# A mixture-of-experts block: the first 14 gathers of the combining stage are issued inside the experts' stage, and the last three weight copies change engine

## The chip, the cores and the metric

One core of a Trainium2 chip runs the whole program. The metric is the device time of one execution in microseconds (us), lower being better. The engines are named as in the profile: PE (TensorE: matmuls), DVE (VectorE), ACT (ScalarE), POOL (GpSimd) and SP (SyncE, which here only starts transfers). Every engine has its own instruction stream and works it off in order; the streams wait for each other on semaphores. Memory traffic goes through 16 DMA engines that all streams share.

## The reference

A hybrid block (four sequence mixers, then a mixture of experts) is computed on 1024 tokens of 1024 floats. Only its end matters here:

```python
def moe_ffn(t, router_w, router_bias, w_gate, w_up, w_down, sh_gate, sh_up, sh_down):
    scores = jax.nn.sigmoid((t @ router_w).astype(jnp.float32))
    _, idx = lax.top_k(scores + router_bias.astype(jnp.float32), TOP_K)
    ...
    y = lax.map(expert_block, (buf_tok.reshape(n_blocks, MOE_BLOCK), blk_exp))
    y = y.reshape(-1, d).astype(jnp.float32) * buf_w[:, None]
    routed = jnp.zeros((n_tok, d), jnp.float32).at[buf_tok].add(y)
    shared = swiglu(t, sh_gate, sh_up, sh_down).astype(jnp.float32)
    return (routed + shared).astype(t.dtype)
```

The output is `rms_norm(x + gf_x * moe_ffn(h_x), final_norm_g)`. `TOP_K` is 8 of 64 experts, `wts` are the chosen scores, normed, and `expert_block` is a gated product (gate, up, down) of 128 rows with one expert's weights. So each token's output needs 8 rows, each made by another expert, wherever in the list of expert rows they stand.

## The kernel before

The program is a row of phases. Each phase has its own semaphores and ends with a barrier of all engines (L136); nothing of the next phase begins earlier. Four phases matter.

**`shared_and_route`** picks the experts, gives every (token, choice) pair a place in the list of expert rows (`DST`, 8 tiles of tokens by 8 choices) and writes small tables for the next phase. `LAST` (called `END` in `experts`) has two numbers for each of the 64 experts: up to which block its weights are copied, and up to which they are read. DVE makes these tables in one long dependent chain. SP stores eight tiles (`rows_before_experts`, L3017) and the shared expert's hidden rows (L3020).

**`experts`** (L3217) works through `NBLK` = 80 blocks of 128 rows, the most that any routing can need. A block has four groups of 32 rows, each group of one expert. From the reference's inputs 286 groups are filled, so blocks 0 to 71 hold rows and blocks 72 to 79 hold none that is ever read; they are computed all the same. Per block: POOL gathers 128 token rows (`gather`, L3368) and copies the down weights of three of the four groups into a scratch area (`copy_down`, L3378: three copies of 128x2048 floats); PE turns the rows (`turn`), multiplies by gate and up weights (`hidden`), turns the product (`fold`) and multiplies by the down weights (`widen`, L3448 and L3451); DVE and ACT copy the gate and up weights, move results out of PSUM and store 512 KB of rows to `expert_rows` in DRAM (`store`, L3495, L3498, L3565). PE's order in a step is `hidden` of the next block, `widen` of this one, `fold` of the next. `widen(b)` waits for `copy_down(b)`, which itself waits for `widen(b-1)`, because there is one scratch area. In the loop POOL has this order: three copies, one gather, three copies, one gather. The phase ends when ACT sees its last two stores landed (L3542).

**`combine`** (L3616) works through 8 tiles of 128 tokens. POOL issues 64 gathers (L3651), eight for each tile: each takes, for 128 tokens, one expert row of 4 KB from `expert_rows`. There are 16 buffers, so the rows of tile t overwrite those of tile t-2:

```python
                if t >= 2 and s == 0:
                    pool.wait_ge(first, t - 1)
                if t >= 2 and 0 < s < BY_DVE:
                    pool.wait_ge(used, (t - 2) * (BY_DVE - 1) + s)
                if t >= 2 and s == BY_DVE:
                    pool.wait_ge(summed, t - 1)
```

Row 0 of a tile is weighted by ACT (L3698), rows 1 to 3 are added by DVE (L3725, three instructions), rows 4 to 7 by PE, as products with diagonal matrices of weights (L3678) that ACT has made (L3689), on top of the shared expert's product (L3671). DVE then adds PE's sum (L3733), applies the gate (L3736) and the residual (L3737); ACT squares it (L3711). After every second tile DVE works out two norms (L3742, L111 to L116) and scales two output tiles (L3747), which SP stores. PE's sum of tile t is called sum(t) in what follows. DVE's order is rows 1 to 3 of tile t, the wait for sum(t), L3733 to L3737, and after even tiles the norms of the two tiles before. DVE's very first wait is for the final gain, 512 KB that SP loads when the phase begins (L3657).

**`block_kernel`** lays all tiles out in one array of SBUF, `arena`, one behind the other. The weight rings of `experts`, `WGU` and `WD`, and everything else in the last phases begin behind `LAST`.

Of the kernel before, what the change touches and what calls it, by code (L numbers as in the profile page):

```python
# [5 lines left out]
I32 = mybir.dt.int32  # L6
# [25 lines left out]
DRING = 5  # L32
BIG = 1e30
# [2930 lines left out]
def shared_and_route(nc, k, ctx, cr, HT, router_w, router_b, wg, wu, X1, base_dram, hid_dram, DST, WK, TAB, LAST,  # L2964
                     IDX):
# [5 lines left out]
    st = sem("base_stored")  # L2971
# [15 lines left out]
    den = cr.take(XT)  # L2987
# [11 lines left out]
    with nc.Block() as block:  # L2999
# [10 lines left out]
        @block.sync  # L3010
        def _(sp):
            sp.dma_start(RW, kc(router_w[0])).then_inc(r_in, 16)
            sp.dma_start(RB, router_b[0:1, :].to_broadcast([P, NE])).then_inc(b_in, 16)
            sp.dma_start(WG, kc(wg[0])).then_inc(gu_in, 16)
            sp.dma_start(WU, kc(wu[0])).then_inc(gu_in, 16)
            for t in range(XT):
                sp.dma_start(base_dram[t * P:(t + 1) * P, :], X1[:, t]).then_inc(st, 16)  # L3017
            for f in range(2):
                sp.wait_ge(hid, 2 * f + 2)
                sp.dma_start(hid_dram[:, f * SEQ:(f + 1) * SEQ], HID[:, f]).then_inc(hid_st, 16)  # L3020
            sp.wait_ge(st, 16 * XT)
            sp.wait_ge(hid_st, 32)
# [70 lines left out]
        def _(dve):  # L3093
# [98 lines left out]
            nc.vector.tensor_copy(LAST[0:1, NE:], SEL[0:1, 0])  # L3192
# [24 lines left out]
def experts(nc, k, ctx, cr, wg, wu, wd, xn_dram, y_dram, TAB, END, IDX, base_dram, hid_dram, sh_down):  # L3217
# [14 lines left out]
    dcopy = sem("downs_copied")  # L3232
# [12 lines left out]
    tiles += [gates_of(NE - 2)[:, h * D:(h + 1) * D] for h in range(2)]  # L3245
    HS, WS = gates_of(NE - 3)[:, 0:2 * SEQ], gates_of(NE - 3)[:, 2 * SEQ:2 * SEQ + 2 * D]
# [30 lines left out]
    with nc.Block() as block:  # L3277
# [86 lines left out]
        @block.gpsimd  # L3364
        def _(pool):
            def gather(b):
                hold(pool, idx, b.n + 1)
                nc.gpsimd.indirect_dma_start(  # L3368
                    out=G[:, b.q], out_offset=None, in_=xn_dram,
                    in_offset=bass.IndirectOffsetOnAxis(ap=ID[:, b.q], axis=0)).then_inc(g_in[b.q], 16)  # L3370

            def copy_down(b, n=1):
                slots = [down_slot_of(pool, b, u) for u in range(SUB - 1)]
                hold(pool, down_arrived, count_of(pool, b, SUB - 2))
                if n:
                    hold(pool, dn, b.n + 1)
                for u in range(SUB - 1):
                    last = nc.gpsimd.tensor_copy(down_copy(u), down_of(slots[u]))  # L3378
                last.then_inc(dcopy, 1)

            for n in range(4):
                gather(Turn.at(n))
            copy_down(Turn.at(0), 0)
            gather(Turn.at(4))
            with pool.Fori(0, TRIPS - 2) as t:
                for off in range(2):
                    copy_down(Turn(t, off + 1))
                    gather(Turn(t, off + 5))
            for n in range(NBLK - 6, NBLK - 1):
                copy_down(Turn.at(n + 1))  # L3390
                if n + 5 < NBLK:
                    gather(Turn.at(n + 5))

        @block.tensor
        def _(pe):
# [41 lines left out]
            def widen(b):  # L3437
                slot = down_slot_of(pe, b, SUB - 1)
                hold(pe, down_arrived, count_of(pe, b, SUB - 1))
                hold(pe, dcopy, b.n + 1)  # L3440
# [36 lines left out]
            widen(Turn.at(NBLK - 1))  # L3477

        @block.scalar
        def _(act):  # L3480
# [65 lines left out]
        def _(dve):  # L3546
# [62 lines left out]
            for n in range(NBLK - 4, NBLK - 1):  # L3609
                step(*(Turn.at(n + d) if n + d < NBLK else None for d in (0, 1, 2, 3, 5)))  # L3610
            store(Turn.at(NBLK - 1))

    return others, gates_of(NE - 1), tiles, HS, WS


def combine(nc, k, ctx, late, arena, DST, WK, y_dram, final_g, out):  # L3616

    others, slot, X1, HS, WS = late
# [6 lines left out]
    g_in, gain_in = [sem(f"rows_{n}") for n in range(NB)], sem("gain")  # L3625
# [4 lines left out]
    G = cr.take(NB, D)  # L3630
# [9 lines left out]
    with nc.Block() as block:  # L3640
        @block.gpsimd
        def _(pool):
            for n in range(XT * TOPK):
# [5 lines left out]
                if t >= 2 and s == BY_DVE:  # L3649
                    pool.wait_ge(summed, t - 1)  # L3650
                nc.gpsimd.indirect_dma_start(  # L3651
                    out=G[:, n % NB], out_offset=None, in_=y_dram,
# [12 lines left out]
        def _(pe):  # L3665
            for t in range(XT):
# [7 lines left out]
                for i in range(BY_PE):  # L3674
                    n = t * TOPK + BY_DVE + i
                    pe.wait_ge(g_in[n % NB], 16 * (n // NB + 1))
                    for h in range(2):
                        last = nc.tensor.matmul(ps[2 * (t % 2) + h][:, :], DG[:, t % 2, i],  # L3678
                                                G[:, n % NB, h * 512:(h + 1) * 512],
# [4 lines left out]
        def _(act):  # L3684
# [8 lines left out]
            def first_row(t):  # L3693
                n = t * TOPK
                act.wait_ge(g_in[n % NB], 16 * (n // NB + 1))
                if t >= 2:
                    act.wait_ge(mix, t - 1)
                nc.scalar.activation(ACC[:, t % 2], G[:, n % NB], ACT.Identity, scale=WK[:, t, 0:1]).then_inc(first, 1)  # L3698
# [15 lines left out]
        def _(dve):  # L3714
            chain = Chain(dve, vch)

            def weighted(t):
                A = ACC[:, t % 2]
                dve.wait_ge(first, t + 1)
                for s in range(1, BY_DVE):  # L3720
# [4 lines left out]
                    nc.vector.scalar_tensor_tensor(A, G[:, n % NB], w, A, ALU.mult, ALU.add).then_inc(used, 1)  # L3725
# [35 lines left out]
def block_kernel(nc, io, out):  # L3761
    ctx = ExitStack()
    with ctx:
# [45 lines left out]
        LAST = small.take(2 * NE).bitcast(I32)  # L3809
# [9 lines left out]
        with Phase(nc) as c:  # L3819
            shared_and_route(nc, k, c, at(small.at), HT, io["router_w"], io["router_bias"], io["sh_w_gate"],  # L3820
                             io["sh_w_up"], X1, base_dram, hid_dram, DST, WK, TAB, LAST, IDX)
        with Phase(nc) as c:
            late = experts(nc, k, c, at(rest), io["exp_w_gate"], io["exp_w_up"], io["exp_w_down"], xn_dram, yb_dram, TAB, LAST, IDX,
                           base_dram, hid_dram, io["sh_w_down"])
        with Phase(nc) as c:
            combine(nc, k, c, late, arena, DST, WK, yb_dram, io["final_norm_g"], out)
# [25 lines left out]
```

## Time and profile before

| what | us |
|---|---|
| median of 3 runs | 2627.65 |
| lowest, highest run | 2626.98, 2632.11 |
| the profiled execution | 2632.72 |
| its span, first to last instruction | 2631.0 |

The profiled execution lies 5.07 us above the median and just above the highest run; 1.72 us of it lie outside the span. Of the span PE is busy 93%, DVE 57%, ACT 37% and POOL 32%, but these are averages over all phases: the mixers until about 1440 us, the routing until 1525, the experts until 2513, the combining until 2631.

### The profile page before, as it was taken

What the parts mean: (1) busy time and instruction counts of PE and PEld (TensorE: products, weight loads), DVE (VectorE), ACT (ScalarE), POOL (GpSimd) and SP (SyncE); (2) the same over time, 40 slices, a digit from 0 to 9 for tenths busy, and PEclk for the clock granted to TensorE, in tenths of its full rate; (3) what the DMA queues carried; (4) which work ended last, traced back from release to release, by engine and by line L of the source; (5) the groups of instructions that cost most, each with busy time, mean ns of one, the idle gap of its engine ahead of it and who ended that gap; (6) DMA issues with size and microseconds to landing.
All of it is one profiled execution on the core that took longest, in us unless ns stands there. A gap on an engine that the chain in (4) does not pass through costs nothing. (4 is left out here: it accounts for less than half of the span.)

```text
span 2631.0 us, 72401 instructions
## 1 busy us (share of the span) xinstructions
PE 2436.1 (93%) x27309; PEld 1318.4 (50%) x27310; DVE 1506.8 (57%) x2601; ACT 967.0 (37%) x1642; POOL 829.4 (32%) x655
## 2 busy tenths in 40 slices
PE   4998999999799898999897978999999999999976
PEld 2446448645699555999543433333333333333332
DVE  3106456764578424666543855666666666666547
ACT  3513116312322123333111134555555555555421
POOL 1000000000454000211000035566666666666563
PEclk9999999999999999999898989999999999999988
DMA  6101312130000200000222178989989898693187
GB/s 238 38 0 53 115 47 68 50 112 1 13 4 4 56 12 1 4 4 4 102 88 99 69 290 299 341 340 371 357 311 365 321 336 325 245 335 121 67 311 285
DMA packets 106808, 408.10 MB, mean 155 GB/s; under 512 B 20889, under 2 KB 34923, under 8 KB 81516
## 3 DMA queue, kind: packets, MB, share of 16 engines
q1 hardware_dynamic: 74348, 287.71, 30.1%
q0 software_dynamic: 20736, 75.51, 7.5%
q10 hardware_dynamic: 11520, 41.95, 4.0%
q8 instruction: 154, 2.52, 0.4%
q14 instruction: 50, 0.41, 0.0%
HBM read 346.40 MB, written 58.72 MB: 154 GB/s over the span
## 5 line engine op out<-in xcount | busy, mean ns | idle before, releaser
L3417 PE MATMUL bank<-arena 128*32 x1280 | 569.5, 598 | 8.6 <-SPq L68 6.3
L3419 PE MATMUL bank<-arena 128*32 128x512 f32 x3840 | 570.6, 598 | 0.0
L3378 POOL COPY arena<-arena 128x2048 f32 x240 | 448.8, 1903 | 332.4 <-PE bank L3451 319.3
L3417 PEld LDWEIGHTS bank<-arena 128*32 128x32 f32 x1280 | 135.0, 110 | 358.4 <-issue 349.5
L3448 PE MATMUL bank<-arena 128*32 x640 | 289.1, 594 | 5.5 <-POOL arena L3378 5.5
L3451 PE MATMUL bank<-arena 128*32 128x512 f32 x1920 | 290.1, 594 | 0.0
L3572 DVE COPY arena<-arena 128x2048 f32 x80 | 135.8, 1698 | 204.0 <-PE bank L3419 187.2
L3509 ACT COPY arena<-arena 128x2048 f32 x80 | 152.0, 1900 | 172.7 <-PE bank L3419 142.2
L3368 POOL DMA_INDIRECT arena<-normed_rows,arena x80 | 164.5, 2056 | 120.4 <-DVE arena L3556 108.5
L1313 PE MATMUL bank<-arena 64*64 64x64 f32 x4480 | 164.8, 219 | 12.6 <-DVE arena L1385 5.4
L3448 PEld LDWEIGHTS bank<-arena 128*32 128x32 f32 x640 | 70.4, 110 | 197.7 <-issue 197.3
L1313 PEld LDWEIGHTS bank<-arena 64*64 64x64 f32 x4480 | 150.1, 135 | 18.2 <-DVE arena L1385 6.5
L3515 ACT COPY arena<-arena 128x2048 f32 x80 | 151.9, 1899 | 0.0
L3419 PEld LDWEIGHTS bank<-arena 128*32 128x32 f32 x3840 | 150.9, 110 | 0.0
L3550 DVE TENSOR_SCALAR arena<-bank,arena 128x128 f32<-128x128 f32 x320 | 109.4, 404 | 40.8 <-PE bank L3402 40.8
L1554 PE MATMUL bank<-arena 128*128 128x512 f32 (+1 forms) x320 | 131.8, 568 | 0.0
L516 PE MATMUL bank<-arena 128*128 128x512 f32 (+1 forms) x320 | 127.3, 552 | 0.0
L3484 ACT ACTIVATE arena<-bank,arena 128x128 f32<-128x128 f32 x320 | 120.9, 465 | 3.8 <-PE bank L3402 3.8
L2551 POOL TENSOR_TENSOR arena<-arena 128x512 f32<-128x512 f32 x10 | 12.8, 1284 | 345.7 <-DVE arena L2617 231.5
L1432 DVE SCALAR_TENSOR_TENSOR arena<-arena 128x945 f32<-128x945 f32 (+2 forms) x96 | 113.8, 1220 | 1.7
L2799 PE MATMUL bank<-arena 128*128 128x512 f32 x256 | 113.5, 600 | 0.0
L1385 DVE TENSOR_TENSOR arena<-arena,bank 128x512 f32<-128x512 f32 x100 | 68.5, 685 | 68.8 <-PE bank L1313 68.2
(558 smaller groups left out, 4330.2 us busy)
## 6 DMA issues: line engine op xcount, KB each, us to landing
arena<-in_exp_w_gate_dram SPq DMA_DIRECT2D x64, 1024.0 KB, 5.9
arena<-in_exp_w_up_dram SPq DMA_DIRECT2D x64, 1024.0 KB, 8.9
arena<-in_exp_w_down_dram SPq DMA_DIRECT2D x64, 1024.0 KB, 9.9
expert_rows<-arena ACTq DMA_DIRECT2D x80, 512.0 KB, 8.9
arena<-in_w_mod_dram SPq DMA_DIRECT2D x32, 512.0 KB, 4.5
arena<-in_x_dram SPq DMA_DIRECT2D x16, 512.0 KB, 7.1
arena<-in_w_mod_dram SPq DMA_DIRECT2D x8, 1024.0 KB, 18.4
arena<-in_w_in_dram SPq DMA_DIRECT2D x4, 1536.0 KB, 10.2
```

The lines of the kernel that those rows point to most:

```text
L516: last = nc.tensor.matmul(k.ps[p % 4][:, 0:width], k.hT[:, c, t * P:(t + 1) * P], W[g][:, c, ws], start=(c == 0), stop=(c == KC - 1))
L1313: last = self.nc.tensor.matmul(self.banks[bank][r, x * HD:(x + 1) * HD], lhsT[r, x], rhs[r, x], start=True, stop=True)
L1554: last = nc.tensor.matmul(k.ps[p % 4][:, 0:w], W[m // 3 % 2][:, c, (m % 3) * P:(m % 3 + 1) * P], k.hT[:, c, a:a + w], start=(c == 0), stop ...
L3368: nc.gpsimd.indirect_dma_start(out=G[:, b.q], out_offset=None, in_=xn_dram, in_offset=bass.IndirectOffsetOnAxis(ap=ID[:, b.q], axis=0)).th ...
L3378: last = nc.gpsimd.tensor_copy(down_copy(u), down_of(slots[u]))
L3417: nc.tensor.matmul(out(SUB - 1), XTT[:, b.q, c, rows(SUB - 1)], W[:, :, c], start=first, stop=end)
L3419: last = nc.tensor.matmul(out(u), XTT[:, b.q, c, rows(u)], WC[:, u, :, c], start=first, stop=end)
L3448: nc.tensor.matmul(ps[6 + half][rows(SUB - 1), :], HT[:, b.q, f, rows(SUB - 1)], W[:, f, c], start=(f == 0), stop=(f == 1))
L3451: last = nc.tensor.matmul(ps[6 + half][rows(u), :], HT[:, b.q, f, rows(u)], WDC[:, u, f, c], start=(f == 0), stop=(f == 1))
L3509: nc.scalar.copy(copy_of(2, LOW), part_of(slot, LOW)).then_inc(lo_a, 1)
L3515: nc.scalar.copy(copy_of(2, HIGH), part_of(slot, HIGH)).then_inc(hi_a, 1)
L3572: nc.vector.tensor_copy(copy_of(0, LOW), part_of(slots[0], LOW))
```

## The change

The routing stage makes one more number (`half_nb`): how far each of the two store semaphores must count before all blocks with rows are stored. It also stores something into the last four blocks of `expert_rows` (`UNSTORED`), four more transfers of 512 KB on SP. In `experts` POOL leaves out `copy_down` of the last block; instead it waits for the stores of all blocks with rows and issues gathers 0 to 13 of the combining. Their buffers are places that the experts no longer use: the token-row buffers (free once all rows are turned), a down slot and half a gate slot of expert 62, and the scratch area of the gate weights (free once PE has done `hidden` of block 79, which is what `up` at 81 says). DVE copies two of the last block's three down weights and ACT the third, each behind its work for block 78. `combine` then issues gathers 14 to 63 and finds the first rows through semaphores that live across both phases. `LAST` grows by two words, so everything behind it in `arena` moves by 8 bytes.

```diff
@@ shared_and_route
+            for t in range(NBLK - UNSTORED, NBLK):
+                sp.dma_start(y_dram[t * P:(t + 1) * P, :], X1[:, 0]).then_inc(filled, 16)
             for f in range(2):
                 sp.wait_ge(hid, 2 * f + 2)
...
-            nc.vector.tensor_copy(LAST[0:1, NE:], SEL[0:1, 0])
+            nc.vector.tensor_copy(LAST[0:1, NE:2 * NE], SEL[0:1, 0])
+            chain(TS(half_nb, up_to[:, NE - 1:NE], 0.5, 0.25, ALU.mult, ALU.add))
+            rounded(half_nb)
+            chain(TS(half_nb, half_nb, 16.0, 16.0, ALU.mult, ALU.add))
+            chain(nc.vector.tensor_copy(LAST[0:1, 2 * NE:2 * NE + 1], half_nb[0:1]))
             gated(3)
             hot_rows(HOT, XT)
@@ experts
+    room = [downs_of(NE - 2)[:, h * D:(h + 1) * D] for h in range(2)]
+    room += [gates_of(NE - 2)[:, h * D:(h + 1) * D] for h in (2, 3)]
+    later = Carve(cr.arena, others)
+    later = [later.take(D) for _ in range(2 * TOPK - len(room))]
+    row_bufs = later[0:2] + room + later[2:]
...
-            for n in range(NBLK - 6, NBLK - 1):
+            for n in range(NBLK - 6, NBLK - 2):
                 copy_down(Turn.at(n + 1))
                 if n + 5 < NBLK:
                     gather(Turn.at(n + 5))
+            def gather_back(n):
+                nc.gpsimd.indirect_dma_start(
+                    out=row_bufs[n], out_offset=None, in_=y_dram,
+                    in_offset=bass.IndirectOffsetOnAxis(ap=DST[:, n // TOPK, n % TOPK:n % TOPK + 1], axis=0)).then_inc(
+                        rows_in[n], 16)
...
+            hold(pool, st[0], stored)
+            hold(pool, st[1], stored)
+            pool.wait_ge(turned, NBLK)
+            for n in range(2):
+                gather_back(n)
+            hold(pool, dcopy, copied)
+            hold(pool, dn, read)
+            for n in range(2, 4):
+                gather_back(n)
+            hold(pool, hi_d, copied)
+            hold(pool, hi_a, copied)
+            hold(pool, up, read)
+            for n in range(4, 6):
+                gather_back(n)
+            pool.wait_ge(up, NBLK + 1)
+            for n in range(6, AHEAD):
+                gather_back(n)
...
+                if last_block:
+                    pe.wait_ge(last_d, 1)
+                    pe.wait_ge(last_a, 1)
+                    pe.sem_inc(dcopy, 1)
...
+            slot = down_slot_of(act, Turn.at(NBLK - 1), 2)
+            hold(act, down_arrived, count_of(act, Turn.at(NBLK - 1), 2))
+            act.wait_ge(dn, NBLK)
+            nc.scalar.copy(down_copy(2), down_of(slot)).then_inc(last_a, 1)
             store(Turn.at(NBLK - 1))
...
+            dve.wait_ge(dn, NBLK)
+            nc.vector.tensor_copy(down_copy(0), down_of(slots[0]))
+            nc.vector.tensor_copy(down_copy(1), down_of(slots[1])).then_inc(last_d, 1)
             store(Turn.at(NBLK - 1))
@@ combine
-            for n in range(XT * TOPK):
+            for n in range(AHEAD, XT * TOPK):
@@ block_kernel
-        LAST = small.take(2 * NE).bitcast(I32)
+        LAST = small.take(2 * NE + 2).bitcast(I32)
```

POOL's stream at the end of `experts` and through `combine`, before: the last copy of the last block's down weights, the end of the phase, and the 64 gathers (`TENSOR_LOAD` reads one number of a table into a register).

```order
L3378 ISA
L3378 COPY arena<-arena 128x2048
L3277 UNCONDITIONAL_BRANCH
L135 ISA
L3641 UNCONDITIONAL_BRANCH
L3651 DMA arena<-expert_rows,arena 128x1024 x64
```

The same place in the changed program, which begins behind the copies of block 78.

```order
L3413 TENSOR_LOAD arena
L3413 ISA x2
L3414 TENSOR_LOAD arena
L3414 ISA x2
L3415 TENSOR_LOAD arena
L3415 ISA x2
L3408 DMA arena<-expert_rows,arena 128x1024 x14
L3290 UNCONDITIONAL_BRANCH
L136 ISA
L3694 UNCONDITIONAL_BRANCH
L3704 DMA arena<-expert_rows,arena 128x1024 x50
```

The three copies of block 79 and their four loads are gone from POOL, and 14 of the 64 gathers stand ahead of the phase's end, behind three loads.

DVE's stream in the changed program, between its stores of block 78 and of block 79 (L3614, the last row here), from the second of three loads on; before, the two stores follow each other at once:

```order
L3275 TENSOR_LOAD arena
L3275 ISA x2
L3272 TENSOR_LOAD arena
L3272 ISA x2
L3663 ISA
L3663 COPY arena<-arena 128x2048
L3664 ISA
L3664 COPY arena<-arena 128x2048
L3614 COPY arena<-bank 128x512
```

Two copies of 128x2048 floats with three loads ahead of them now stand between the two stores; ACT has one such copy with two loads, behind its move of block 79's turned product and ahead of its store of block 79.

## Rows read from the trace of the kernel before

**Rows 1.** Busy time by stretch: length, PE, PEld, DVE, ACT, POOL, clock, DMA share, GB/s.
```profile
2534.00:2594.00 60.00, 56.43 (x131) 24.27 (x130) 50.24 (x68) 19.16 (x39) 45.97 (x47) 1.00 1.02 409
2494.00:2511.00 17.00, 8.88 (x66) 2.27 (x58) 1.80 (x3) 1.93 (x4) 5.57 (x3) 0.90 0.13 53
2380.00:2420.00 40.00, 40.00 (x364) 14.84 (x360) 25.32 (x40) 21.70 (x33) 27.03 (x15) 1.00 0.34 119
```

**Rows 2.** The chain that ended last, near its end: start, length, what.
```profile
2582.38 11.24 DMA arena<-expert_rows,arena
...
2593.75 8.82 PE bank L3678 x16
```

**Rows 3.** POOL in order of time: start, length, line, count, idle before it.
```profile
2457.17 2.18 POOL L3368 DMA_INDIRECT arena<-normed_rows,arena  x1 [0.16 <-issue]
...
2474.99 5.57 POOL L3378 COPY arena<-arena 128x2048 f32 x3 [6.21 <-PE bank L3451]
2486.76 5.57 POOL L3378 COPY arena<-arena 128x2048 f32 x3 [6.20 <-PE bank L3451]
2497.64 5.57 POOL L3378 COPY arena<-arena 128x2048 f32 x3 [5.31 <-PE bank L3451]
2513.70 0.96 POOL L3651 DMA_INDIRECT arena<-expert_rows,arena  x1 [10.49 <-POOLq L136]
...
2596.33 1.03 POOL L3651 DMA_INDIRECT arena<-expert_rows,arena  x1 [0.31 <-issue]
```

**Rows 4.** Lines L3368 and L3651: shortest, median, longest in ns.
```profile
L3368 POOL DMA_INDIRECT arena<-normed_rows,arena x80: 932/2182/2351, 1526.4 to 2457.2; - x80
...
L3651 POOL DMA_INDIRECT arena<-expert_rows,arena x64: 933/938/1751, 2513.7 to 2596.3; - x64
```

**Rows 5.** PE in order of time, in the combining.
```profile
2513.03 5.36 PE L3671 MATMUL bank<-arena 128*128 128x512 f32 x8 [4.65 <-PEq L136]
2524.76 9.75 PE L3678 MATMUL bank<-arena 128*128 128x512 f32 x16 [6.37 <-DMA arena<-expert_rows,arena]
2534.35 3.60 PE L3671 MATMUL bank<-arena 128*128 128x512 f32 x8
2537.78 7.03 PE L3678 MATMUL bank<-arena 128*128 128x512 f32 x16
2544.65 3.60 PE L3671 MATMUL bank<-arena 128*128 128x512 f32 x8
```

**Rows 6.** DVE in order of time, last blocks and combining.
```profile
2456.39 1.71 DVE L3572 COPY arena<-arena 128x2048 f32 x1 [2.27 <-PE bank L3419]
2458.02 1.22 DVE L3573 COPY arena<-arena 128x2048 f32 x1
...
2497.49 0.69 DVE L3565 COPY arena<-bank 128x512 f32<-128x512 f32 x1 [2.60 <-PE bank L3451]
...
2538.34 4.06 DVE L3725 SCALAR_TENSOR_TENSOR arena<-arena 128x1024 f32<-128x1024 f32 x3
...
2577.45 1.28 DVE L3733 TENSOR_TENSOR arena<-arena,bank 128x512 f32<-128x512 f32 x2 [1.75 <-PE bank L3678]
...
2602.66 1.28 DVE L3733 TENSOR_TENSOR arena<-arena,bank 128x512 f32<-128x512 f32 x2 [4.72 <-PE bank L3678]
...
2626.07 1.28 DVE L3747 SCALAR_TENSOR_TENSOR arena<-arena 128x1024 f32<-128x1024 f32 x1
```

**Rows 7.** ACT's last transfer of expert rows, in order of time.
```profile
2509.23 0.34 ACTq L3498 DMA_DIRECT2D expert_rows<-arena  x1
```

**Rows 8.** The convolutions' line on DVE: shortest, median, longest ns, forms.
```profile
L1432 DVE SCALAR_TENSOR_TENSOR arena<-arena x96: 1195/1206/1270, 318.4 to 648.2; 128x945 f32<-128x945 f32 x48, 128x960 f32<-128x960 f32 x24, 128x1008 f32<-128x1008 f32 x24
```

**Rows 9.** Transfers, median us to landing: from 2440 us on; the whole run.
```profile
expert_rows<-arena ACTq DMA_DIRECT2D x7, 512.0 KB, 2.7
...
expert_rows<-arena ACTq DMA_DIRECT2D x80, 512.0 KB, 8.9
```

**Rows 10.** DVE in the routing stage, in order of time.
```profile
1511.69 0.83 DVE L3110 TENSOR_TENSOR arena<-arena 128x640 f32<-128x640 f32 x1 [0.82 <-PE bank L3065]
```

More of the change, by code:

```diff
@@ L2986, in shared_and_route @@
     OFF, NB, END, ST, ONE, step, up_to = (cr.take(NE) for _ in range(7))
-    den = cr.take(XT)
+    den, half_nb = cr.take(XT), cr.take(1)
     blk, nb_le, bx = cr.take(NTAB), cr.take(NTAB, NE), cr.take(3, NTAB)
@@ L3476, in _ @@
                 step(Turn.at(n), Turn.at(n + 1), Turn.at(n + 3) if n + 3 < NBLK else None)
-            widen(Turn.at(NBLK - 1))
+            widen(Turn.at(NBLK - 1), True)
         @block.scalar
@@ L3610, in _, with combine @@
                 step(*(Turn.at(n + d) if n + d < NBLK else None for d in (0, 1, 2, 3, 5)))
+            slots = [down_slot_of(dve, Turn.at(NBLK - 1), u) for u in (0, 1)]
+            hold(dve, down_arrived, count_of(dve, Turn.at(NBLK - 1), 1))
+            dve.wait_ge(dn, NBLK)
+            nc.vector.tensor_copy(down_copy(0), down_of(slots[0]))
+            nc.vector.tensor_copy(down_copy(1), down_of(slots[1])).then_inc(last_d, 1)
             store(Turn.at(NBLK - 1))
-    return others, gates_of(NE - 1), tiles, HS, WS
-def combine(nc, k, ctx, late, arena, DST, WK, y_dram, final_g, out):
-    others, slot, X1, HS, WS = late
+    return others + len(later) * D, gates_of(NE - 1), tiles, HS, WS, row_bufs
+def combine(nc, k, ctx, late, arena, DST, WK, y_dram, final_g, out, g_in):
+    others, slot, X1, HS, WS, G = late
     cr = Carve(arena, others)
@@ L3624, in combine @@
     BY_PE = TOPK - BY_DVE
-    g_in, gain_in = [sem(f"rows_{n}") for n in range(NB)], sem("gain")
+    gain_in = sem("gain")
     first = sem("first_row_weighted_by_act")
@@ L3651, in _ @@
                 nc.gpsimd.indirect_dma_start(
[L3652 removed]
+                    out=G[n % NB], out_offset=None, in_=y_dram,
                     in_offset=bass.IndirectOffsetOnAxis(ap=DST[:, t, s:s + 1], axis=0)).then_inc(g_in[n % NB], 16)
@@ L3697, in first_row @@
                     act.wait_ge(mix, t - 1)
-                nc.scalar.activation(ACC[:, t % 2], G[:, n % NB], ACT.Identity, scale=WK[:, t, 0:1]).then_inc(first, 1)
+                nc.scalar.activation(ACC[:, t % 2], G[n % NB], ACT.Identity, scale=WK[:, t, 0:1]).then_inc(first, 1)
             diagonals(0)
@@ L3820, in block_kernel @@
             shared_and_route(nc, k, c, at(small.at), HT, io["router_w"], io["router_bias"], io["sh_w_gate"],
-                             io["sh_w_up"], X1, base_dram, hid_dram, DST, WK, TAB, LAST, IDX)
+                             io["sh_w_up"], X1, base_dram, hid_dram, DST, WK, TAB, LAST, IDX, yb_dram)
+        rows = Phase(nc)
+        rows_in = [rows.semaphore(f"rows_back_{n}") for n in range(2 * TOPK)]
         with Phase(nc) as c:
             late = experts(nc, k, c, at(rest), io["exp_w_gate"], io["exp_w_up"], io["exp_w_down"], xn_dram, yb_dram, TAB, LAST, IDX,
-                           base_dram, hid_dram, io["sh_w_down"])
+                           base_dram, hid_dram, io["sh_w_down"], DST, rows_in)
         with Phase(nc) as c:
-            combine(nc, k, c, late, arena, DST, WK, yb_dram, io["final_norm_g"], out)
+            c.held += rows.held
+            combine(nc, k, c, late, arena, DST, WK, yb_dram, io["final_norm_g"], out, rows_in)
 _INS = ['x', 'c', 'ctx', 'c_ctx', 'norm1_g', 'norm2_g', 'w_mod', 'b_mod', 'w_in', 'w_out',
```

23 lines of the change are left out of this document (14 added, 9 removed).

## The prediction

> **What bounds the kernel now.** The change touches the last 130 us, so I read those, beginning with the chain that ended last. From the end of the experts on it runs through POOL's gathers one after the other, leaves them only for the landing of a late one (11.24 us) and then goes through PE's sums [rows 2] and DVE's last tiles to the final scaling at 2626.07 to 2627.35 [rows 6]. But POOL is not alone. In the busy times of 2534 to 2594 PE has 56.4 of 60 us, DVE 50.2, POOL 46.0 plus the 0.3 us of issue between gathers, and the DMA engines show a share of 1.02 at 409 GB/s [rows 1]. Four resources run at nearly the same pace of some ten us per tile:
>
> - POOL: from 2513.70 to 2596.33 for 63 gathers [rows 3], 1.31 us each, 10.5 us per tile.
> - PE: from one tile's shared product to the next, 2534.35 to 2544.65, 10.30 us [rows 5].
> - DVE: two tiles and two norms from 2577.45 to 2602.66, less the 4.72 us in which it waited [rows 6], so 20.5 us, 10.25 per tile.
> - DMA: eight gathers of 0.524 MB are 4.19 MB, at 409 GB/s 10.3 us, and 11.5 us when an output tile of 0.524 MB goes out as well.
>
> So taking work from POOL alone would gain little. What the change can take away is different: the time in which none of the others could work. PE begins the combining at 2513.03, then waits 6.37 us for a row, and has its first sum at 2524.76 + 9.75 = 2534.51 [rows 5]. Meanwhile, before the phase, from 2494 to 2511, the DMA engines show a share of 0.13 and POOL is busy 5.6 of 17 us [rows 1]. The gathers can be put there if their data is there: blocks with rows end at 71, a block takes 11.77 us (POOL's copies begin at 2474.99 and 2486.76 [rows 3]), so the stores of the last ones with rows are done eight blocks, over 80 us, before the stores of the last empty ones.
>
> **Step 1, the last block.** POOL's three copies, 5.57 us from 2497.64 [rows 3], are removed. DVE ends its store of block 78 at 2497.49 + 0.69 = 2498.18 [rows 6] and then has three register loads and two copies. The copies are like the pair 1.71 and 1.22 [rows 6], 2.93 us. The loads have no row of their own; from below they cost nothing, from above the 2.27 us that DVE stood still ahead of such a pair, which held three loads and a wait for PE [rows 6]. I take 1.0, as the wait was in there too. DVE is done at 2502.1, ACT earlier (it has one of the three copies, a third of POOL's 5.57). Against POOL's 2503.21 the last block becomes 1.1 us shorter (bounds 2.1 and -0.2). ACT's last store, issued at 2509.23 [rows 7], goes at 2508.1.
>
> **Step 2, the end of the experts' phase.** Two things can now end it.
> The store: a quiet one lands in 2.7 us, one beside the weight streams in 8.9 [rows 9]. From 2509.23 to PE's start at 2513.03 are 3.8 us, so 1.1 us lie between landing and start. The new store goes out among gathers, but of one stream; I take 5.0, which gives 2508.1 + 5.0 + 1.1 = 2514.2.
> POOL: free at 2486.76 + 5.57 = 2492.33 [rows 3], three loads (1.0, bounds 0 and 2.3), 14 gathers at 1.31 us, 18.4. All the places are free by then except that of the gate scratch, which needs `hidden` of block 79; PE's order puts that ahead of `widen` of block 78, which was over when DVE's store began at 2497.49 [rows 6], while six gathers go first, to about 2501, so that wait costs nothing. A gather beside DVE's copies is dearer: the one of 2457.17 lasted until 2459.35, just past DVE's copy pair that ended at 2459.24 [rows 3, 6], and the loop's gathers have a median of 2.18 us against 0.94 in the combining [rows 4]. One such pair is left in the stretch, +1.24. So POOL is done at 2513.0, and the phase ends at 2514.1.
> Both say that the combining starts 1.1 us later than before. Bounds: -1.5 (store in 2.7 us, no price for loads) and +5 (store in 8.9 us).
> The rule that speaks against the change here is in the Trainium skill, SBUF — State Buffer, "SBUF: two separate sides": while DVE runs a fast copy of fp32 in SBUF, GpSimd cannot write descriptors, so its DMAs wait. Hung on that rule: the trace agrees for the gather of 2457.17; were all 14 to meet copies and last 2.18, step 2 would cost 17 us more instead of 1.24, but DVE has only two such copies there.
>
> **Step 3, the first sum.** Rows 4 to 7 of tile 0 are issued by about 2506 and, at 11.24 us for the latest landing seen [rows 2], are there by 2517. PE goes from the shared product (5.36 at the start, at the lower clock) straight to the rows (7.03 at the full one [rows 5]): sum(0) comes 12.4 us after the start instead of 2534.51 - 2513.03 = 21.5. Gain 9.1. If PE's clock is still low there, the row of 9.75 bounds it: gain 6.4. DVE's wait for the gain costs up to 8.9 [rows 9] and its three additions 4.06 [rows 6]: 13.0 against 12.4, hidden but for half a us that it has time to make up.
>
> **Step 4, six tiles.** From sum(0) at 2534.51 to sum(6) at 2593.75 + 8.82 = 2602.57 [rows 2] PE took 68.1 us; at its own pace it is 6 x 10.30 = 61.8. The 6.3 us between are its waits for rows and the low clock behind them. Do the rows come earlier now? Gather 17 waits until DVE has used a row of tile 0, gather 20 until sum(0), so POOL's head start shrinks from 14 gathers to some 11 us. From then on the four rows of PE go out within 5.2 us behind sum(t-2), land up to 11.24 later, 16.4 in all, and the last is needed 10.3 + 3.6 + 5.2 = 19.1 us behind that sum. In volume, tiles with an output need 11.5 us of DMA, 1.2 more than PE's pace, for the four or five last tiles: 5 to 6 us, against 11 of head start. So nearly all of the 6.3 is gained; I leave 1.0 (bounds 0 and 6.3).
> DVE must follow: from sum(4) to its readiness for sum(6) it needs 20.5 us, PE 20.6. It just does, and from here DVE is the bound.
>
> **Step 5, the tail.** From DVE's first instruction on sum(6), 2602.66, to its last, 2627.35, are 24.7 us, in which it waits for neither PE nor a row; unchanged, as is the last output.
>
> **Hidden or nothing.** In the routing DVE has five more small operations, about 0.9 us, ahead of a place where it stood still 0.82 us for PE [rows 10]: 0.1. SP's four fills lie behind the eight stores and far ahead of the end of that phase, hidden under DVE's chain; without that cover they would cost four times 2.7. The loops over blocks keep their instructions.
>
> **Sum.** 9.1 + 6.3 - 1.0 - 1.1 - 0.1 = 13.2 us. The profiled execution would go from 2632.72 to 2619.5, and the median of 2627.65, 5.07 below it, to 2614.4. I say 2614.5.
>
> **Rivals.**
> 1. The stalls stay: DMA is the bound after all, because what POOL may issue early is limited by the 16 buffers. For it: share 1.02, and 458 GB/s asked for against 409. Then step 4 gives nothing: 13.2 - 5.3 = 7.9, 2619.7.
> 2. All goes better: store and loads at their lower bounds, no stall. 9.1 + 6.3 + 1.5 - 0.1 = 16.8, 2610.8. Against it: the store shares the engines with the gathers.
> 3. The early gathers hold the phase: each lasts the longest seen, 2.35 [rows 4], plus 0.3. POOL then ends at 2530.4, the start moves by 18.5 and the change costs 4.2: 2631.9. It turns to a loss from 2.35 us per gather with its gap. For it: the loop's median of 2.18. Against it: the 64 in the combining have a median of 0.94 beside a busy DVE [rows 4].
> 4. The change does not do what it says: the wait for the stores, `st`, lets go only with the last one. Then 14 gathers begin at about 2513, the start moves by some 19.5, and the loss is 5: 2633. The numbers speak against it: 72 blocks with rows, 36 per semaphore.
> 5. Slower: everything behind `LAST` stands 8 bytes further, and DVE's copies of weights (1.22 us for 2048 floats) fall to the rate of 1.28 for 1024 [rows 6]. DVE has 25.3 of 40 us in the blocks [rows 1], 7.4 of each 11.77, four copies among it: slack 4.3, so it decides from 1.1 us more per copy. At 1.3 more, DVE needs 12.6, and 80 blocks take 70 us longer: 2684. Against it: the convolution reads at shifts of one float and takes 1.20 us at the shortest for 945 elements or a few more [rows 8], no dearer; but that is not a copy.
>
> **Chances and range.** Forecast (2611 to 2618) 0.62; rival 1 (2618 to 2622) 0.19; rival 2 0.07; rivals 3 and 4 0.04 each; rival 5 0.04. The range of 8 in 10 runs from 2609.5 to 2621.5: it leaves out rivals 3 to 5, and of rival 1 the end. Within 0.2% is 5.3 us, about what this measurement can tell from no change. Faster by more: the forecast, rivals 1 and 2 and nothing of the rest, 0.88, less a little for a start 5 us late together with stalls: 0.86. Same: rivals 3 and 4, mostly, and that: 0.08. Slower: 0.06.
>
> **What the profile would show.** Step 1: PE's wait ahead of the last `widen` falls from 5.5 us to about 4.4, with DVE named. Step 2: 14 gathers between 2493 and 2513 of about 0.94 us, one or two of 2; the start of the combining near 2514; an ACT store that lands in about 5. Step 3: no DMA wait of PE in tile 0, sum(0) some 12.4 us behind the start. Step 4: PE's waits for DMA below 2 us in all, POOL waiting for DVE and PE in places, sum(6) some 74 us behind the start. Step 5: 24.7 us as before, DVE without a wait. I am wrong if the phase ends later than 2518, if PE still waits for rows in tiles 4 to 7, or if the loop of blocks is no longer 11.8 us.

## The result, and the profile after

Eighteen runs of the changed kernel have a median of 2624.36 us (2620.29 to 2629.69), eighteen of the kernel before 2628.59 (2624.23 to 2638.16). The ratio is 0.9978, with a 95% interval of 0.9971 to 0.9985: by it the change is 5.8 us faster (3.9 to 7.6; the two medians alone lie 4.2 apart), where 13.2 were forecast. The time lies above the range of 2609.5 to 2621.5.

The profiled execution has a span of 2621.5 us (before: 2631.0). Of these 9.5 us, 4.0 lie ahead of DVE's store of block 78, and they cannot be put down to the change: in the runs below, which share the change's routing and its loop of blocks, that store begins anywhere between 2492 and 2504 us. So from here on times are counted from the start of this store, 2497.49 before [rows 6] and 2493.46 after, and written with a plus. The span ends at +133.54 before and at +128.00 after: 5.5 us, which agrees with the ratio.

DVE of the changed kernel in order of time, around the last block (start, length, line, work, idle time before it and what ended it):

```profile
2493.46 0.69 DVE L3614 COPY arena<-bank 128x512 f32<-128x512 f32 x1 [2.60 <-PE bank L3496]
2496.11 1.23 DVE L3663 COPY arena<-arena 128x2048 f32 x1 [1.96 <-issue]
2497.25 1.23 DVE L3664 COPY arena<-arena 128x2048 f32 x1
2503.90 0.69 DVE L3614 COPY arena<-bank 128x512 f32<-128x512 f32 x1 [5.41 <-PE bank L3496]
2524.19 4.07 DVE L3778 SCALAR_TENSOR_TENSOR arena<-arena 128x1024 f32<-128x1024 f32 x3 [19.60 <-DMA arena<-in_final_norm_g_dram]
```

POOL of the changed kernel: the last copies, the first and some of the 14 early gathers (L3408), and the first gather of the combining:

```profile
2482.74 5.57 POOL L3391 COPY arena<-arena 128x2048 f32 x3 [6.19 <-PE bank L3496]
2488.45 0.97 POOL L3408 DMA_INDIRECT arena<-expert_rows,arena  x1 [0.15 <-issue]
...
2495.93 1.53 POOL L3408 DMA_INDIRECT arena<-expert_rows,arena  x1 [0.30 <-issue]
2497.76 1.52 POOL L3408 DMA_INDIRECT arena<-expert_rows,arena  x1 [0.30 <-issue]
...
2505.80 0.94 POOL L3408 DMA_INDIRECT arena<-expert_rows,arena  x1 [0.30 <-issue]
2519.69 0.94 POOL L3704 DMA_INDIRECT arena<-expert_rows,arena  x1 [12.95 <-POOLq L137]
```

The early gathers are where they were meant to be, and done at 2506.74. But the combining's first gather comes 12.95 us later. PE's rows, where those of [rows 5] stood:

```profile
2519.05 5.14 PE L3724 MATMUL bank<-arena 128*128 128x512 f32 x8 [15.23 <-PEq L137]
2524.03 7.04 PE L3731 MATMUL bank<-arena 128*128 128x512 f32 x16
2530.91 3.60 PE L3724 MATMUL bank<-arena 128*128 128x512 f32 x8
2534.35 7.04 PE L3731 MATMUL bank<-arena 128*128 128x512 f32 x16
```

From its start on, the combining runs as forecast: no wait between the shared product and the rows, and 10.31 us per tile, up to the last one, where PE waits 0.31 us for a row. But PE waited 15.23 us at the phase's end, where it had waited 4.65 [rows 5]. The busy times by stretch (length, PE, PEld, DVE, ACT, POOL, clock, DMA share, GB/s) show what it did not wait for:

```profile
2506.00:2510.00 4.00, 0.00 (x0) 0.00 (x0) 0.00 (x0) 0.00 (x0) 0.74 (x1) 0.80 1.03 419
2510.00:2514.00 4.00, 0.00 (x0) 0.00 (x0) 0.00 (x0) 0.00 (x0) 0.00 (x0) 0.50 0.75 303
2514.00:2518.00 4.00, 0.00 (x0) 0.00 (x0) 0.00 (x0) 0.00 (x0) 0.00 (x0) 0.50 0.00 0
```

In the last four microseconds no engine works and no byte moves. Someone is still held, and the page counts that instruction as no work. The trace has records of it: `nc.Block()` puts a DRAIN at the end of GpSimd's stream. Its record begins far ahead of the last gather, so its length holds waiting too, and only its end tells when GpSimd came through. GpSimd's DRAIN records of the phase's end (start, length, end):

```
before  2497.89  11.95  2509.84
after   2491.99  26.12  2518.11
```

The semaphore events of the trace give the landings beside it. Put together, counted from the store of block 78:

| event | before | after |
|---|---|---|
| PE begins the last `widen` | +5.87 | +5.44 |
| DVE copies the last store | +10.96 | +10.44 |
| ACT issues it | +11.74 | +11.22 |
| it has landed (time in flight) | +14.38 (2.64) | +18.14 (6.93) |
| ACT is at the phase's end | +14.63 | +18.39 |
| last early gather issued | | +13.28 |
| last early row landed | | +20.76 |
| GpSimd's DRAIN ends | +12.34 | +24.65 |
| the combining starts on PE | +15.54 | +25.59 |

Before, GpSimd's DRAIN was over 2.3 us ahead of ACT, hidden. After, it ends 6.3 us behind ACT, and 3.89 us behind the landing of the last row. So the start moved by 10.05 us: -0.5 for the shorter block, +4.3 for the slower store, and +6.3 for GpSimd. That it is the drain and nothing else at the barrier is argued so far from the order of these events; the experiments test it.

The rest fits the forecast. DVE's first instruction on the last sums, where [rows 6] had 2602.66, and its last one:

```profile
2593.06 1.29 DVE L3786 TENSOR_TENSOR arena<-arena,bank 128x512 f32<-128x512 f32 x2
...
2616.49 1.28 DVE L3800 SCALAR_TENSOR_TENSOR arena<-arena 128x1024 f32<-128x1024 f32 x1
```

### The profile page after: what moved, and what is told of

Same layout as the page of the kernel before. It is cut to its first block and busy times, and to the rows that moved or that the text cites. A ratio compares the mean times of both kernels' runs of the same rounds, so it can differ in the third digit from the quotient of the medians.

```text
span 2621.5 us, 72431 instructions
## 1 busy us (share of the span) xinstructions
PE 2427.9 (93%) x27309; PEld 1312.9 (50%) x27310; DVE 1506.5 (57%) x2608; ACT 968.7 (37%) x1643; POOL 828.2 (32%) x652
## 5 line engine op out<-in xcount | busy, mean ns | idle before, releaser
L3457 PEld LDWEIGHTS bank<-arena 128*32 128x32 f32 x1280 | 132.4, 108 | 359.4 <-issue 350.3
L1314 PE MATMUL bank<-arena 64*64 64x64 f32 x4480 | 165.3, 220 | 12.4 <-DVE arena L1386 5.4
L3493 PEld LDWEIGHTS bank<-arena 128*32 128x32 f32 x640 | 69.5, 109 | 198.2 <-issue 197.7
L3459 PEld LDWEIGHTS bank<-arena 128*32 128x32 f32 x3840 | 148.3, 108 | 0.0
```

The lines of the kernel that those rows point to most:

```text
L1314: last = self.nc.tensor.matmul(self.banks[bank][r, x * HD:(x + 1) * HD], lhsT[r, x], rhs[r, x], start=True, stop=True)
L3457: nc.tensor.matmul(out(SUB - 1), XTT[:, b.q, c, rows(SUB - 1)], W[:, :, c], start=first, stop=end)
L3459: last = nc.tensor.matmul(out(u), XTT[:, b.q, c, rows(u)], WC[:, u, :, c], start=first, stop=end)
L3493: nc.tensor.matmul(ps[6 + half][rows(SUB - 1), :], HT[:, b.q, f, rows(SUB - 1)], W[:, f, c], start=(f == 0), stop=(f == 1))
```

## The experiments

Five theories on what ends the phase were set against each other. A: GpSimd's drain waits for its own gathers to land and some 4 us more. B: the last store, late among the gathers, ends it. C: the drain lasts 11.4 us from the last issue, landed or not. D: a fixed sum wherever GpSimd issued transfers in the phase. E came after the first four runs. All kernels compute the full result. Every ratio is to the kernel before on the same chip; the numbers in brackets are its 95% interval, and the table at the end of this section has all of them.

**Fewer gathers (`e1_ahead8`).**

```diff
-AHEAD, UNSTORED = 14, 4
+AHEAD, UNSTORED = 8, 4
```

> Eight gathers are issued early instead of 14, all else as in the change. Times are counted from the start of the store of block 78 on DVE, where the combining begins on PE at +25.6 us with 14 and at +15.5 before the change. Theory A (GpSimd's drain at the phase's end waits until its own gathers have landed and some 4 us more): the last of eight is issued at about +7, lands at about +13, the drain ends at +17 and the combining starts at about +18; the rows of tile 0 are all there, so sum(0) still comes 12 us behind the start, tile 1 may wait 1 to 2 us for its rows: about 5 to 6 us faster than with 14, near 2618.5. Theory B (the last store, late among the gathers, ends the phase, and the drain is only named because it comes with it): the store is alone from +13 on and lands in 3 to 4 us, start at about +16.5. Theory C (the drain takes 11.4 us from the last issue on, landed or not): start at about +19.5. Theory D (a phase with any GpSimd transfer near its end pays a fixed sum at its end): start stays near +25, no faster than with 14.

The combining started at +17.49, the span ended at +122.25, and the ratio is 0.9965 (0.9952 to 0.9977). PE and the last store of this kernel:

```profile
2514.37 6.70 PE L3724 MATMUL bank<-arena 128*128 128x512 f32 x8 [6.24 <-PEq L137]
```
```profile
2508.98 0.34 ACTq L3543 DMA_DIRECT2D expert_rows<-arena  x1
```

The store landed in 2.63 us, at +14.73, so it did not end the phase: B fails here. The last row landed at +12.90, and the drain ended 3.65 us behind it, 10.78 behind the end of the last issue: less than C's 11.4, though not far from it. D fails too, since the start moved by 8 us. Six gathers fewer are a gain of 5.8 us at the end of the span.

**Only the copies moved (`e2_ahead0`).**

```diff
-AHEAD, UNSTORED = 14, 4
+AHEAD, UNSTORED = 0, 4
...
-            for n in range(2):
+            for n in range(min(2, AHEAD)):
                 gather_back(n)
...
```

The loops over gathers 2, 3 and 4, 5 are bounded in the same way.

> No gather is issued early; only the last block's three copies have changed from POOL to DVE and ACT. Theory A: POOL's last transfer landed long before, so its drain is over early; ACT's last store ends the phase and lands in 2.7 us. The last block is 0.5 us shorter, so the combining starts at about +15 us behind the store of block 78 (before: +15.5), sum(0) comes 21.5 behind the start as before: 0.5 to 1 us faster than before, not to be told from it. Theory D (fixed sum for the drain): start at +20 or later, 5 us slower than before.

Ratio 0.9997 (0.9988 to 1.0006): the copies alone are worth nothing that can be measured. GpSimd's DRAIN started 1.9 us behind its last copy, with all gathers landed 30 us before, and yet took 6.60 us, to +3.33. The combining started at +16.89, 1.9 us later than expected, mostly for another reason: PE's clock. The last `widen` has eight pairs of lines like those below. Behind PE's wait, its first six ran at the lower of the two levels of its clock (1.2 GHz; a granted clock of 0.50 from 2498.0 to 2502.5); in the changed kernel the first three did. Of this run:

```profile
2498.08 1.05 PE L3493 MATMUL bank<-arena 128*32 x1 [5.47 <-DVE arena L3664]
...
2502.34 1.06 PE L3493 MATMUL bank<-arena 128*32 x1
...
2503.87 0.59 PE L3493 MATMUL bank<-arena 128*32 x1
```

From run to run the last `widen` begins between +5.3 and +5.9, and DVE's copy of the last store between +10.4 and +12.3: most of that spread is the number of slow pairs.

**POOL waits for the rows itself (`e3_wait`).**

```diff
             for n in range(6, AHEAD):
                 gather_back(n)
+            for n in range(AHEAD):
+                pool.wait_ge(rows_in[n], 16)
```

> The change, and POOL waits itself, ahead of the phase's end, until all 14 rows have landed. Theory A: the end stays where it is, some 4 us behind the last landing, so the combining starts at +25.6 as in the change, and the drain behind the wait is only some 4 us long. Theory C (11.4 us from the last issue): the same start, and the drain ends 11.4 us behind the last issue. A fixed drain of 6 to 12 us behind POOL's last instruction: start 3 to 8 us later than in the change.

This run decided against A and C. The last row landed at +22.2, POOL's DRAIN began at +22.48 and lasted 7.74 us; the combining started at +31.16, 5.6 us later than in the change, inside what a fixed drain would give as well. One run took 2631.29 us.

```profile
2526.67 5.68 PE L3726 MATMUL bank<-arena 128*128 128x512 f32 x8 [19.06 <-PEq L137]
```

So a drain with nothing in flight has work of its own, 6.6 us behind 80 gathers and 7.74 behind 94: 0.0825 and 0.0823 us for each gather of the phase. With the last rows still in flight when it begins, only half of that, 3.89 us for 94, comes behind the landing. This is theory E: the drain goes over all gathers issued since the drain before it, twice at 0.041 us each, and the second time begins when the last has landed. The two prices are measured; the two passes are a picture that fits them, which no record shows. The kernel before agrees: its DRAIN ended 6.63 us behind the last copy, with 80 gathers.

**Four gathers earlier (`e4_spread`).**

```diff
             for n in range(NBLK - 6, NBLK - 2):
                 copy_down(Turn.at(n + 1))
...
+                if n == NBLK - 5:
...
+                    gather_back(2)
+                    gather_back(3)
+                if n == NBLK - 4:
...
+                    gather_back(4)
+                    gather_back(5)
```

> All 14 gathers are issued early, but four of them two and three blocks earlier, between the weight copies of blocks 76 to 78, so that only ten stand behind the last copy. Theory A: the last gather is issued some 4 to 5 us earlier than in the change and lands as much earlier, the drain and the start of the combining follow: +21 instead of +25.6, and all that the change gains behind the start is kept, so 4 to 5 us faster than the change, near 2620. Theory B: the store still goes out beside gathers and lands late, start at +19 to +20. Theory D: start stays at +25, no change.

Start at +19.12, end at +121.59, ratio 0.9971 (0.9961 to 0.9981). The last issue came 5.1 us earlier than in the change, the last landing 6.5 us, and the drain ended 3.89 us behind it, as for the change's 94 gathers. The start is where B had it (+19 to +20) and not where A had it (+21), but that is luck: the store landed in 4.12 us, at +15.52, 2.7 us ahead of the drain's end, so B fails again, and A's time was off because the rows landed sooner than it assumed.

**No drain (`e5_nodrain`).** The experts' semaphores are held in `kept` and cleared at the program's end, so with GpSimd's drain the clearing behind the phase and the second barrier that follows it go too.

```diff
-    with nc.Block() as block:
+    with nc.Block(no_gpsimd_drain=True) as block:
...
-        with Phase(nc) as c:
-            late = experts(nc, k, c, ...
+        kept = Phase(nc)
+        late = experts(nc, k, kept, ...
...
-            c.held += rows.held
+            c.held += rows.held + kept.held
```

> The change, with the phase's end built without GpSimd's drain: the engines still meet there, but GpSimd only by semaphore, and the experts' semaphores are cleared at the program's end. Theory E (formed from the first four runs: the drain at a phase's end goes twice over all the gathers that GpSimd issued in the phase, 0.0415 us for each of them each time, and the second pass begins only when the last one has landed; 94 gathers are 3.9 us behind the last landing) and theory A (4 us behind its landings) say alike: the end is then ACT's, whose last store lands 18.1 us behind the start of the store of block 78, so the combining starts at +19 instead of +25.6: 6.3 us faster than the change, near 2618. Theory B (the store ends the phase): no change, 2624.

Start at +19.18, end at +122.00, ratio 0.9952 (0.9938 to 0.9965). What now ends the phase is ACT: its store landed at +18.62, after 7.06 us.

```profile
2515.71 5.32 PE L3724 MATMUL bank<-arena 128*128 128x512 f32 x8 [8.47 <-PEq L3290]
```

B's "no change" fails. The start moved by 6.41 us. With ACT last, PE began 1.16 us behind the store's landing before and 0.56 here, so 0.6 us come from the clearing and the barrier; the store landed 0.5 us later than in the change; the 6.3 us that are left are those put down to GpSimd above.

**One drain earlier (`e6_reset`).**

```diff
                 if n + 5 < NBLK:
                     gather(Turn.at(n + 5))
+                if n == NBLK - 4:
+                    pool.drain()
```

> The change, with one more GpSimd drain behind the weight copies of block 77, where its 80 gathers of the loop have long landed and GpSimd would wait 6.2 us for PE. Theory E: that drain takes 80 x 2 x 0.0415 = 6.6 us, 0.4 more than the gap, and the one at the phase's end has only 14 gathers left to go over: it ends 0.6 us behind the last landing instead of 3.9. The combining starts at +22.3 instead of +25.6; with the 0.4 us lost, about 2.9 us faster than the change, near 2621.5. A drain that pays for transfers in flight only (theory A), or a fixed sum (D): the end keeps its 3.9 us behind the landing, and the run is 0 to 0.4 us slower than the change.

Start at +22.26, as E said (22.3), and the drain at the phase's end was over 0.61 us behind the last landing (0.6 expected; A and D said 3.9). The drain put in ended 6.63 us behind the last copy ahead of it (6.6). So the cost is not fixed: it hangs on the gathers since the last drain. The time did not follow: ratio 0.9978 (0.9967 to 0.9990), as the change itself. The drain was to hide in a gap of 6.2 us; but POOL's four loads came behind it, in time that the gap had held as well:

```profile
2473.88 5.57 POOL L3391 COPY arena<-arena 128x2048 f32 x3 [6.20 <-PE bank L3498]
2489.11 5.57 POOL L3391 COPY arena<-arena 128x2048 f32 x3 [9.66 <-issue]
```

The copies of block 78 began 15.23 us behind those of block 77 instead of 11.76: 3.5 us lost ahead of the store from which the others are counted, not 0.4, and 3.2 won behind it.

**No wait for the last stores either (`e7_nostore`), and with the spread (`e8_spread_nostore`).**

```diff
-            act.wait_ge(st[0], 16 * (TRIPS + 2))
-            act.wait_ge(st[1], 16 * (TRIPS + 2))
...
+            for s in y_st:
+                act.wait_ge(s, 8 * NBLK + 16)
```

The first two lines stood at the end of the experts' phase, the others stand at the end of `combine`. The store itself stays.

> As the run without the drain, and ACT waits for the landing of its last two stores only at the end of the program (nobody reads those rows). What holds the phase then is GpSimd's issue of the 14th gather, 13.3 us behind the start of the store of block 78, and DVE's last store copy at +11.2. The combining starts at about +14 instead of +25.6. The rows of tile 0 are there by +19, when PE wants them, so what the change gains behind the start is kept: 11 to 11.5 us faster than the change, near 2613. If instead the landings themselves are what PE waits for (the gathers are late whatever the phase's end does), PE waits up to 5 us in tile 0 and half of it is lost: 2618.

> As the run before, with four of the 14 gathers issued between the weight copies of blocks 76 to 78. GpSimd is done at +8.2, so DVE's last store copy at about +11.3 ends the phase and the combining starts at +12: 2 us faster than without the spread, near 2611. If DVE or DMA, not PE's start, sets the pace of the combining by now, the two runs are alike.

`e7_nostore` started at +12.70 and ended at +117.45, ratio 0.9931 (0.9917 to 0.9945). The start was better than the +14 expected: it came ahead of the end of POOL's last issue (+13.14). Here the rows became late, not in tile 0 but in the last ones:

```profile
2572.48 7.12 PE L3729 MATMUL bank<-arena 128*128 128x512 f32 x16 [1.00 <-DMA arena<-expert_rows,arena]
...
2585.13 7.12 PE L3729 MATMUL bank<-arena 128*128 128x512 f32 x16 [2.10 <-DMA arena<-expert_rows,arena]
```

`e8_spread_nostore` started at +12.16 and ended at +113.34, 4.1 us sooner where 2 were expected: 0.5 at the start, and 2.6 because its rows were in time until the last tile, where PE waited 0.53. It is the fastest: 2608.75 us, ratio 0.9917 (0.9903 to 0.9931) to the kernel before.

```profile
2505.65 3.67 PE L3723 MATMUL bank<-arena 128*128 128x512 f32 x8 [1.72 <-PEq L3290]
2509.16 7.04 PE L3730 MATMUL bank<-arena 128*128 128x512 f32 x16
```

PE stood still for only 1.72 us, and its first shared product took 3.67 us at the full clock (granted 1.00), where the change's, behind 15.23 us, took 5.14 (granted 0.70 over its length).

**All 16 buffers (`e9_ahead16`), and the bare end without early gathers (`e10_bare_end`).** The first is `e8_spread_nostore` with `AHEAD` at 16, the second `e7_nostore` with `AHEAD` at 0.

> As the run with the spread and without drain and store wait, with all 16 buffers filled early instead of 14. GpSimd is done at about +10.7, still ahead of DVE's last store copy, so the combining starts at +12.2 as there. With the rows as the limit of the last tiles, the 0.5 us that PE still waits in the last one goes, and the run is 0.5 to 1 us faster; with DVE and PE as the limit nothing changes. Either way not to be told from that run, near 0.992 of the time before. If two more gathers in front of the last store make PE or DVE wait for something, it is slower by 1 us or more.

> No gather is issued early, but the phase's end is without GpSimd's drain and without the wait for the last stores. It tells what the cheaper end alone is worth: the combining starts at about +12.5 to +13.5 instead of +15.5 before, sum(0) still comes some 21 us behind the start. If the early gathers are what makes the rest of the fastest run's gain (theory E), this one is only 2 to 4 us faster than before, 0.9985 to 0.9992 of its time; if the end alone makes it, 0.993.

`e9_ahead16`: ratio 0.9937 (0.9924 to 0.9949), 1.8 us later at the end than with 14. It lost 1.2 us at the start, as its last `widen` ran longer at the low clock (store at +11.69), and PE still waited for rows in the last two tiles (0.35 and 0.59). So two more buffers give nothing; whether they cost something is not settled by one profile. `e10_bare_end`: ratio 0.9985 (0.9976 to 0.9994), as theory E said, end at +129.33; it started at +13.98 instead of +12.5 to +13.5, with six slow pairs in its last `widen`. The cheap end alone gives about 4 us; PE then waits for the first rows instead:

```profile
2505.96 3.67 PE L3722 MATMUL bank<-arena 128*128 128x512 f32 x8 [1.73 <-PEq L3290]
2518.02 10.04 PE L3729 MATMUL bank<-arena 128*128 128x512 f32 x16 [8.39 <-DMA arena<-expert_rows,arena]
```

| kernel | start | end of span | ratio to before |
|---|---|---|---|
| before | +15.54 | +133.54 | 1 |
| the change | +25.59 | +128.00 | 0.9978 |
| `e1_ahead8` | +17.49 | +122.25 | 0.9965 |
| `e2_ahead0` | +16.89 | +131.37 | 0.9997 |
| `e3_wait` | +31.16 | +134.10 | one run |
| `e4_spread` | +19.12 | +121.59 | 0.9971 |
| `e5_nodrain` | +19.18 | +122.00 | 0.9952 |
| `e6_reset` | +22.26 | +124.84 | 0.9978 |
| `e7_nostore` | +12.70 | +117.45 | 0.9931 |
| `e8_spread_nostore` | +12.16 | +113.34 | 0.9917 |
| `e9_ahead16` | +13.34 | +115.13 | 0.9937 |
| `e10_bare_end` | +13.98 | +129.33 | 0.9985 |

The drains, by the number of gathers since the drain before. Behind the last landing, where gathers were in flight: 14 gathers, 0.61 us (`e6_reset`); 50, 2.09 (the change's combining); 56, 2.33 (`e1_ahead8`, combining); 64, 2.65 (before, combining); 88, 3.65 (`e1_ahead8`); 94, 3.89 (the change). Between the first and the last that is (3.89 - 0.61) / 80 = 0.041 us a gather.

## Why the prediction was wrong, step by step

The forecast was that the change gains 13.2 us; it gained 5.8. One step failed, step 2. Two of the prediction's signs of being wrong came: the phase ended later than 2518 (PE began the next at 2519.05), and PE waited for a row in tile 7, if only 0.31 us.

- **Step 1, the last block: right in kind.** PE's wait ahead of the last `widen` is 5.07 us with DVE named (4.4 said), as these two lines show, before and after:

```profile
2503.36 1.06 PE L3448 MATMUL bank<-arena 128*32 x1 [5.50 <-POOL arena L3378]
```
```profile
2498.90 1.06 PE L3493 MATMUL bank<-arena 128*32 x1 [5.07 <-DVE arena L3664]
```

  The block became 0.5 us shorter instead of 1.1, mainly since DVE's three loads took 1.96 us instead of 1.0, inside the bounds; its two copies took 2.37 instead of 2.93.
- **Step 2, the end of the phase: this failed.** It said that the combining starts 1.1 us later, with bounds of -1.5 and +5; it started 10.05 later. Two of its terms were mis-sized. The store was given 5.0 us in flight and took 6.93; `e1_ahead8`, where the last gathers were issued 6 us ahead of the store, has 2.63, so the gathers in flight are the cause. And "POOL is done at 2513.0, and the phase ends at 2514.1" took GpSimd as done with its last issue. POOL's issue was done even earlier, at +13.28 where 2513.0 is +15.5; but the phase cannot end before GpSimd's drain, which waits for the landings and then goes over 94 gathers. `e5_nodrain` shows the price, some 6.3 us of its 6.41, and `e6_reset` what it hangs on. What was there to be seen: in [rows 3] POOL stood still for 10.49 us at the old phase's end, of which 6.63 were the drain, and the prediction did not take that time apart. Its lower bound of -1.5 was wrong by its own terms, too: with loads that cost nothing, POOL is done at 2512.0, and the start does not move.
- **The price of a gather beside DVE's copies: right.** Two gathers took 1.53 and 1.52 us beside the copies at 2496.11 and 2497.25, all others 0.93 to 0.97: 1.2 us more in all, as step 2 had it (1.24). By the Trainium skill, SBUF — State Buffer, "SBUF: two separate sides", a fast fp32 copy on DVE keeps GpSimd from writing descriptors. The trace agrees for these two: each took 0.6 us longer. The other 12 had no such copy beside them.
- **Step 3, the first sum: right.** sum(0) came 12.02 us behind the start (12.4 said), a gain of 9.46 (9.1), with no wait for a row. DVE had to wait for the final gain until 2524.19, 5.1 us behind the start, and had time to spare.
- **Step 4, six tiles: right, and a little better.** From sum(0) to sum(6) 61.88 us instead of 68.06: a gain of 6.2, where 6.3 less 1.0 was said. POOL waited for DVE and PE in places, as forecast, and for ACT. Rival 1, that DMA is the bound and the stalls stay, fell: the DMA engines were as full as before, but PE was busy throughout:

```profile
2531.00:2593.00 62.00, 62.00 (x146) 27.32 (x145) 53.91 (x70) 21.04 (x42) 45.22 (x44) 1.00 1.00 383
```

  In `e7_nostore`, where the combining starts 13 us earlier, rows did become late again.
- **Step 5, the tail: right.** 24.71 us, 24.7 said.
- **Rivals 3 to 5 did not occur as written.** The gathers did not last 2.35 us, the wait for the stores let go at once, and DVE's copies took 1.22 to 1.23 us as before. Rival 3's heading, that the early gathers hold the phase, came true all the same, not by their issue but by their landing and the drain.

The sum with the measured terms: 9.46 + 6.2 - 10.05 = 5.6, beside 5.5 in the spans and 5.8 by the ratio. What failed is not the idea: with the cheap end it is worth over 20 us in `e8_spread_nostore`, of which the cheap end alone has 4 (`e10_bare_end`). The start of the combining is set by who reaches the phase's end last, and the change made that engine GpSimd.

## What to carry to other kernels

Before transfers are moved ahead of a phase's end, ask what that end itself does on the engine that issues them: here the drain on GpSimd waited for their landing and then had work for each gather of the phase, 3.9 us for 94, and the profile's page books it as idle time behind the queue. Where a phase boundary only orders engines, build it without GpSimd's drain, clear its semaphores later, and wait for a transfer where its data is read or its buffer reused; here that, with four gathers issued sooner, turned a gain of 0.2% into one of 0.8%. An idle time at a barrier is the latest of several arrivals, so write down every engine's arrival before moving one of them.

## What the runs showed of the hardware

- GpSimd's DRAIN costs about 0.083 us for each gather (128 rows of 4 KB) issued since the drain before, also when all have long landed (6.60 us for 80, 7.74 for 94), and about 0.041 us each behind the last landing when some are in flight (3.89 us for 94, 0.61 for 14).
- This does not hold without limit. In the five runs without the drain (`e5_nodrain` and `e7_nostore` to `e10_bare_end`), with 144 gathers and no drain in between, the drain at the end of the combining was over 2.71 us behind the last landing each time, what 65 gathers would take. Why stays open.
- A 512 KB store lands in 2.6 us with the gathers out of the way (before, `e1_ahead8`, `e2_ahead0`), in 4.1 and 5.4 us where the last of them went out 3 us ahead of it (`e4_spread`, `e8_spread_nostore`), and in 6.6 to 8.9 us in the midst of them or 1.6 us behind the last (six runs). A wait for such a store can be the end of a phase though nobody reads it: 6.5 us between `e5_nodrain` and `e7_nostore`.
